# Softmax of the last two attentions: one bias-and-maximum instruction over all keys, one exponential, the mask on GpSimd, and scores issued ahead of the value product

### Which function is being tuned?

```python
# attention 2 (swa_mixer): a window of 128 over the sequence, a learned sink per head
valid = (jnp.abs(q_pos[:, None] - k_pos[None, :]) <= SWA_WINDOW) & (k_pos >= 0) & (k_pos < L)
valid = jnp.concatenate([valid, ctx_valid], 1)          # context keys: all valid
s = jnp.einsum('bqhgd,bkhd->bhgqk', q_b, k_b) * scale
p = softmax_f32(jnp.where(valid, s, NEG_INF), sink_g)   # the sink is one more column, dropped after
return jnp.einsum('bhgqk,bkhd->bqhgd', p, v_b)
...
# attention 3 (na_mixer): a table of relative biases and a mask over the sequence, none over the context
s_lat = jnp.einsum('bjqhd,bjkhd->bhjqk', q_b, k_s) * scale + bias
s_ctx = jnp.einsum('bjqhd,bkhd->bhjqk', q_b, k_c) * scale
p = softmax_f32(jnp.where(valid, jnp.concatenate([s_lat, s_ctx], -1), NEG_INF))
o = jnp.einsum('bhjqk,bjkhd->bjqhd', p[..., :nkey], v_s) + jnp.einsum('bhjqk,bkhd->bjqhd', p[..., nkey:], v_c)
```

### What was edited?

VectorE's `shift` becomes one `tensor_tensor_reduce` over all 512 keys of a head: it adds a bias of both halves (for the context half a stretch of zeros), starts the maximum at the sink (attention 2) or at -3e38 (attention 3), and writes the shifted scores of both halves to SBUF, which frees the score bank. The separate maximum of the context half and the maximum with the sink go. ScalarE then takes one exponential over 512 columns in place of two over 256, with one sum; `norm` adds the sink's exponential in attention 2 and has no sum to form in attention 3. The mask of attention 3 is added by GpSimd, one head at a time, right behind the loads of the next head's table. On TensorE the value product of a pair goes from behind the transposes of odd steps from 5 on to between the scores and the transposes of even steps from 6 on. The zeros of the context half in attention 2 come with the `rope` constant, which grows from 1024 to 1280 columns.

```diff
--- before.py
+++ after.py
@@ -190,7 +190,7 @@
     f[:, 1536:1920] = np.concatenate([near, P + p[:, None] - q[None, :], near], 1)
     f[:, 1920:2048] = (p[:, None] >= p[None, :])
 
-    r = np.zeros((P, 1024), np.float32)
+    r = np.zeros((P, 1280), np.float32)
     t = np.arange(S)
     half = 16
     freqs = 10000.0 ** (-np.arange(half) / half)
@@ -312,7 +312,7 @@
         wq = W(0, 8, S)
         kx, kxs = W(2048, 2, S), W(2560, 2, S)
         wv = W(3072, 2, S)
-        rope = work[:, 10240:11264]
+        rope = work[:, 10240:11520]
 
         nq = W(0, 8, S)
         nk = W(2048, 8, S)
@@ -321,6 +321,15 @@
         pT = X(0, 4, 4, S)
         zbuf = {2: [W(4096 + 512 * i, 512) for i in range(6)], 3: [W(6144 + 512 * i, 512) for i in range(6)]}
         btab = W(9216, 4, 6, GRID_W)
+        no_bias = W(10752, S)
+
+        def score_bias(L, h, qb):
+
+            if L == 2:
+                seg = rope[:, 512:1280].rearrange("p (a b) -> p a b", b=S)
+                return seg[:, 0:3:2] if qb == 0 else seg[:, 1:3]
+            at = 9216 + 384 * (h % 4) + GRID_W * (2 - 2 * qb)
+            return work[:, at:2 * 10752 - at].rearrange("p (a b) -> p a b", a=2)[:, :, 0:S]
 
 
         hc = res[:, 1]
@@ -607,13 +616,13 @@
 
                 for g in range(6):
                     job(f"in3.{g}", 4 if g < 2 else 8 if g < 4 else 6, panel(w_in, g))
-            for n in range(HQ + 4):
+            for n in range(HQ + 5):
                 if n < HQ:
                     job(f"aS{L}.{n}", 2)
+                if n >= 6 and n % 2 == 0:
+                    job(f"aO{L}.{(n - 6) // 2}", 1)
                 if 2 <= n < HQ + 2:
                     job(f"aT{L}.{n - 2}", 2)
-                if n >= 5 and n % 2:
-                    job(f"aO{L}.{(n - 5) // 2}", 1)
             for g in range(2):
                 job(f"out{L}.{g}", 4, panel(w_o, g))
             job(f"rms{L}b", 1)
@@ -701,6 +710,7 @@
         nsq_done = sem("head_squares_ready")
         wroute_in = sem("router_weights_loaded")
         out_done = sem("output_stored")
+        bias_ready = sem("bias_masked")
         dist_in, x_in = sem("distances_loaded"), sem("input_loaded")
         c_sq, c_cent, c_u = sem("ctx_squares"), sem("ctx_scaled"), sem("ctx_modulated")
         c_nsq, c_nrm, c_nsq3, c_nrm3 = (sem(f"ctx_{n}") for n in (
@@ -1373,18 +1383,8 @@
                                 r = mm(B(tiles[d])[:, S * far:S * far + S], q[:, P * qb:P * qb + P], keys)
                                 if far:
                                     r.then_inc(filled[bank_of[tiles[d]]], 1)
-                    if 2 <= n < HQ + 2:
-                        v = n - 2
-                        for d in range(2):
-                            t = T(f"aT{L}.{v}", d)
-                            z = zbuf[L][(2 * v + d) % 6]
-                            pe.wait_ge(soft_p, SB0[L] + 2 * v + d + 1)
-                            o = open_tile(t)
-                            for kb in range(4):
-                                r = pe.transpose(o[:, P * kb:P * kb + P], z[:, P * kb:P * kb + P], ident)
-                            r.then_inc(filled[bank_of[t]], 1)
-                    if n >= 5 and n % 2:
-                        pair = (n - 5) // 2
+                    if n >= 6 and n % 2 == 0:
+                        pair = (n - 6) // 2
                         for v in (2 * pair, 2 * pair + 1):
                             is_moved(pe, T(f"aT{L}.{v}"))
                             is_moved(pe, T(f"aT{L}.{v}", 1))
@@ -1400,6 +1400,16 @@
                                     val = (nv, nvc)[kb // 2][:, kb % 2, 64 * v:64 * v + 64]
                                 calls.append((o[64 * j:64 * j + 64, 0:S], val, pT[:, v % 4, kb], kb == 0, kb == 3))
                         one_tile(t, lambda o: calls)
+                    if 2 <= n < HQ + 2:
+                        v = n - 2
+                        for d in range(2):
+                            t = T(f"aT{L}.{v}", d)
+                            z = zbuf[L][(2 * v + d) % 6]
+                            pe.wait_ge(soft_p, SB0[L] + 2 * v + d + 1)
+                            o = open_tile(t)
+                            for kb in range(4):
+                                r = pe.transpose(o[:, P * kb:P * kb + P], z[:, P * kb:P * kb + P], ident)
+                            r.then_inc(filled[bank_of[t]], 1)
                 for pair in range(HQ // 2):
                     is_moved(pe, T(f"aO{L}.{pair}"))
 
@@ -1797,15 +1807,12 @@
             def attention(L):
                 def exps(q):
                     h, qb = SEQ[q]
-                    tS = T(f"aS{L}.{q // 2}", q % 2)
                     act.wait_ge(soft_z, SB0[L] + q + 1)
                     sm = tiny[:, 16 + 16 * (q % 4):32 + 16 * (q % 4)]
                     z = zbuf[L][q % 6]
-                    f(z[:, S:2 * S], B(tS)[:, S:2 * S], ACT.Exp, bias=sm[:, 4:5],
-                      accum_out=sm[:, 6:7]).then_inc(moved[bank_of[tS]], 1)
                     if L == 2:
                         f(sm[:, 8:9], C("sink", h, 1), ACT.Exp, bias=sm[:, 4:5])
-                    f(z[:, 0:S], z[:, 0:S], ACT.Exp, bias=sm[:, 4:5], accum_out=sm[:, 7:8]).then_inc(soft_e, 1)
+                    f(z, z, ACT.Exp, bias=sm[:, 4:5], accum_out=sm[:, 6:7]).then_inc(soft_e, 1)
 
                 def turned(q):
                     h, qb = SEQ[q]
@@ -2517,32 +2524,24 @@
                             is_filled(dve, T(f"aT{L}.{n - 3}", d))
                         t = T(f"aS{L}.{n}", d)
                         is_filled(dve, t)
-                        r = dve.tensor_reduce(sm[:, d, 0:1], B(t)[:, S:2 * S], AX_X, ALU.max)
-                    step(r)
-                    if L == 2:
-                        step(tt(sm[:, :, 0], sm[:, :, 0], C("sink", h, 2), ALU.max))
-                    elif qb == 0:
-                        for d in range(2):
-                            dve.wait_ge(bias_in[(h + d) % 4], 32 * (h // 4 + 1))
-                        tb = btab[:, h % 4:h % 4 + 2].rearrange("p b j w -> p (b j) w")
-                        step(tt(tb, tb, K("namask").unsqueeze(1).broadcast_to([P, 12, GRID_W]), ALU.add))
+                        if L == 3 and qb == 0:
+                            dve.wait_ge(bias_ready, h + d + 1)
+                        r = dve.tensor_tensor_reduce(
+                            out=zbuf[L][(2 * n + d) % 6].rearrange("p (a b) -> p a b", a=2),
+                            in0=B(t)[:, :].rearrange("p (a b) -> p a b", a=2), in1=score_bias(L, h + d, qb), scale=1.0,
+                            scalar=C("sink", h + d, 1) if L == 2 else -3e38, op0=ALU.add, op1=ALU.max,
+                            accum_out=sm[:, d, 1:2])
+                        r.then_inc(moved[bank_of[t]], 1)
                     for d in range(2):
-                        if L == 2:
-                            bias = rope[:, 512 + S * qb:512 + S * qb + S]
-                        else:
-                            j = 2 - 2 * qb
-                            bias = btab[:, (h + d) % 4, j:j + 4].rearrange("p j w -> p (j w)")
-                        r = dve.tensor_tensor_reduce(
-                            out=zbuf[L][(2 * n + d) % 6][:, 0:S], in0=B(T(f"aS{L}.{n}", d))[:, 0:S], in1=bias, scale=1.0,
-                            scalar=sm[:, d, 0:1], op0=ALU.add, op1=ALU.max, accum_out=sm[:, d, 1:2])
-                    step(r)
+                        is_moved(dve, T(f"aS{L}.{n}", d))
                     ts(sm[:, :, 4], sm[:, :, 1], -1.0, None, ALU.mult).then_inc(soft_z, 2)
 
                 def norm(n):
                     sm = scalars(n)
                     dve.wait_ge(soft_e, SB0[L] + 2 * n + 2)
-                    step(dve.tensor_reduce(sm[:, :, 10], sm[:, :, 6:9 if L == 2 else 8], AX_X, ALU.add))
-                    step(dve.reciprocal(sm[:, :, 11], sm[:, :, 10]))
+                    if L == 2:
+                        step(tt(sm[:, :, 10], sm[:, :, 6], sm[:, :, 8], ALU.add))
+                    step(dve.reciprocal(sm[:, :, 11], sm[:, :, 10 if L == 2 else 6]))
                     for d in range(2):
                         z = zbuf[L][(2 * n + d) % 6]
                         ts(z, z, sm[:, d, 11:12], None, ALU.mult).then_inc(soft_p, 1)
@@ -2606,13 +2605,24 @@
             pool.dma_start(rope, a["rope"]).then_inc(rope_in, 16)
             pool.wait_ge(soft_z, SB0[3])
             rpb = a["na_rpb"]
+            pool.memset(no_bias, 0.0)
+
+            def masked(h):
+                pool.wait_ge(bias_in[h % 4], 32 * (h // 4 + 1))
+                tb = btab[:, h % 4]
+                pool.tensor_tensor(tb, tb, K("namask").unsqueeze(1).broadcast_to([P, 6, GRID_W]), ALU.add)\
+                    .then_inc(bias_ready, 1)
+
             for h in range(HQ):
                 if h >= 4:
-                    pool.wait_ge(soft_z, SB0[3] + 4 * ((h - 4) // 2) + 3 + h % 2)
+                    pool.wait_ge(soft_z, SB0[3] + 4 * ((h - 4) // 2) + 4)
                 for b in range(2):
 
```

(3 more changed lines are left out.)

### What did one profiled run look like?

One profiled execution on the slowest core, in us unless ns is written; L12 is line 12 of the kernel. 1 busy time (PEld: TensorE's weight loads), 2 busy tenths in 40 slices (PEclk: granted clock), 3 DMA queues, 4 the chain that ended last, 5 costly groups with the idle time before them and its releaser, 6 DMA issues.

```text
span 2413.2 us, 28505 instructions
## 1 busy us (share of the span) xinstructions
PE 2146.3 (89%) x11388; PEld 1522.5 (63%) x11388; DVE 830.3 (34%) x1920; ACT 450.4 (19%) x1140; POOL 27.2 (1%) x43
## 2 busy tenths in 40 slices
PE   5999989888997897989888987797999999799999
PEld 3767734464563674866454544585788887468888
DVE  4745454220121367431112232268143015731000
ACT  1222233110000213110001111228100011531000
POOL 0000000000000000000000000000000000200000
PEclk8999999999999999999998999999999999899999
DMA  9989599999999794089989998930277433213420
GB/s 395 411 347 397 219 422 419 421 392 406 420 410 420 308 370 191 1 357 421 420 335 421 415 381 343 381 113 19 102 286 281 172 122 140 68 45 137 150 112 18
DMA packets 94194, 675.05 MB, mean 280 GB/s; under 512 B 10848, under 2 KB 11136, under 8 KB 12528
## 3 DMA queue, kind: packets, MB, share of 16 engines
q1 hardware_dynamic: 91296, 664.84, 68.2%
q0 software_dynamic: 2048, 5.21, 0.8%
q10 hardware_dynamic: 720, 3.18, 0.3%
HBM read 672.14 MB, written 1.05 MB: 279 GB/s over the span
## 4 chain that ended last, share of the span: by engine, by line
PE 69%; DMA 19%; DVE 8%; issue 2%; ACT 1%; SPq 1%; DVEq 0%; ACTq 0%
PE bank L820 68%; DMA ring<-in_moe_w 18%; DMA ring<-in_even_w_in 1%; DVE work L2535 1%; SPq L738 1%; PE bank L1384 1%; ACT work L1502 1%; DVE tiny L2520 0%; DVE work L2548 0%; DVE scratch L2031 0%; DVE work L2528 0%; DVE work L2179 0%; ACT scratch L1502 0%; DVE work L2213 0%; DVE tiny L2185 0%
## 5 line engine op out<-in xcount | busy, mean ns | idle before, releaser
L820 PE MATMUL bank<-u,ring 128*128 128x256 f32 x2912 | 644.7, 383 | 23.2 <-ACT u L1502 11.0
L820 PEld LDWEIGHTS bank<-u,ring 128*128 128x128 f32 x2912 | 559.0, 192 | 105.2 <-issue 27.3
L820 PE MATMUL bank<-ring,work 128*32 128x512 f32 (+2 forms) x2880 | 409.1, 657 | 120.6 <-DMA ring<-in_moe_w 102.2
L820 PEld LDWEIGHTS bank<-ring,work 128*32 128x32 f32 (+2 forms) x2880 | 121.3, 123 | 363.6 <-issue 361.8
L820 PE MATMUL bank<-scratch,ring 128*128 128x256 f32 x1120 | 257.7, 386 | 6.0 <-ACT scratch L1502 6.0
L820 PEld LDWEIGHTS bank<-scratch,ring 128*128 128x128 f32 x1120 | 210.9, 192 | 62.9 <-issue 28.6
L1502 ACT ACTIVATE work<-bank 128x256 f32<-128x256 f32 (+2 forms) x144 | 69.7, 486 | 931.4 <-PE bank L820 742.4
L820 PE MATMUL bank<-work 128*128 128x128 f32 (+4 forms) x1120 | 184.9, 337 | 24.5 <-ACT work L1502 7.0
L820 PEld LDWEIGHTS bank<-work 128*128 128x128 f32 (+2 forms) x1120 | 152.9, 196 | 58.6 <-issue 26.4
L820 PE MATMUL bank<-work,ring 128*128 128x256 f32 x704 | 152.4, 379 | 2.5 <-DVE work L2571 2.5
L820 PEld LDWEIGHTS bank<-work,ring 128*128 128x128 f32 x704 | 133.6, 190 | 21.4 <-issue 3.3
(11 more groups left out here) (248 smaller groups left out, 1665.1 us busy)
## 6 DMA issues: line engine op xcount, KB each, us to landing
ring<-in_moe_w SPq DMA_DIRECT2D x360, 1024.0 KB, 15.3
ring<-in_w_ada_t SPq DMA_DIRECT2D x52, 1024.0 KB, 10.1
ring<-in_w_ada SPq DMA_DIRECT2D x44, 1024.0 KB, 13.1
ring<-in_w_gate_up SPq DMA_DIRECT2D x44, 1024.0 KB, 6.7
ring<-in_w_down SPq DMA_DIRECT2D x23, 1024.0 KB, 6.9
ring<-in_ctx_gate_up SPq DMA_DIRECT2D x22, 1024.0 KB, 17.6
ring<-in_even_w_in SPq DMA_DIRECT2D x14, 1024.0 KB, 12.5
ring<-in_odd_w_in SPq DMA_DIRECT2D x12, 1024.0 KB, 10.2
```

What stands on the lines that cost most here:

```text
L820: return pe.matmul(o, l, r, start=start, stop=stop, skip_group_check=True)
```

### How long did it take before?

| | before |
|---|---|
| median of 3 runs | 2417.3 us (2414.80 to 2417.99) |
| span of the profiled execution | 2413.2 us |
| TensorE matmul busy | 2146.3 us (89%) |
| VectorE busy | 830.3 us (34%) |
| ScalarE busy | 450.4 us (19%) |
| GpSimd busy | 27.2 us (1%) |
| chain that ended last | PE 69%, DMA 19%, DVE 8%, issue 2%, ACT 1% |

### Did it help?

Run time went down by 1.0%.

The changed kernel takes 2390.57 us (median of 4 runs, 2387.05 to 2394.48) against 2416.16 us before: a ratio of 0.9895 (95% interval 0.9881 to 0.9909), 25.6 us less. The profiled run is the slowest of the four, with a span of 2392.7 us against 2413.2; its attention 2 begins 3.3 us later than before (first shift at 1632.18 us against 1628.86). That start differs by execution: in the ten traces of this document it lies between 1626.23 and 1632.18 us.

The account below looks back on a forecast made before the run. The prediction took a loop through VectorE and TensorE to bound both attentions, and TensorE to bound the pair afterwards. Gains of 6 and 17 us made 23, taken as 21 for less overlap at the ends: 2396 us, between 2387 and 2408.

Parts of the forecast that it names:

- a loop bounds the pair of heads and the product leaves it: Both attentions: no engine is busy throughout; scores issued ahead of the value product take it out of the scores-to-scores loop.
- TensorE's clock comes back in attention 3: Attention 3: clock stays near 1.00 as TensorE's idle time shrinks; 50 matmuls 6.28 us busy, against 7.93 at 0.83.
- the shorter softmax as a saving of VectorE's time: Attention 3: with the mask gone too, VectorE's work per pair falls from 7.1 to 5.7 us; ScalarE loses two starts a step.
- The sum: Both attentions: 6 us gained in attention 2 and about 17 in attention 3, together 23 us, taken as 21.
- The pair bound by TensorE: A pair of heads: TensorE's 6.28 us bound it, about 6.7 us with hand-overs; 6 us gained over attention 2's 8 pairs.
- The mask on GpSimd: Attention 3: second head's mask, about 1 us, waits behind two 0.67 us loads; some 0.8 us exposed, about 7.3 us a pair.
- The slow pairs of attention 3: Attention 3: six throttled pairs gain 2.6 us each and two more 0.9 us each, about 17 us.
- strongest way to a slower kernel: Attention 3: GpSimd's mask takes some 5 us a head, TensorE at half clock, 11 us pairs, 2420 us; slower by over 0.2%: 0.03.

### Why was the prediction right, and where its sizes were off?

The main cause of the measured 25.6 us is that the loop from one step's scores to the scores two steps later became shorter in both attentions, by two parts of the change that each do it alone: issuing the next scores ahead of the value product took 16.2 us off the kernel by itself, and the short softmax (one shift and one exponential over 512 columns), with the mask left on VectorE behind the wait for the scores, took off 21.4 us. Between the first shift and the last product the change took 10.6 us off attention 2 and 13.6 us off attention 3. Of the short softmax, VectorE's part and ScalarE's part were not run apart.

*That a loop bounds the pair of heads and the product leaves it* was right. A pair of attention 2 fell from 7.49 us to 6.84 with the new order alone, to 7.11 with the short softmax alone, and to 6.05 with both. With one alone something else binds: VectorE's longer old work in the first case, the product still in the loop in the second. With both, TensorE is busy in all of the pair.

*That TensorE's clock comes back in attention 3* was right, and it is a large part of the gain there. The same 50 matmuls of a pair were busy 7.93 us at a granted clock of 0.83, with stretches at 1.2 GHz, and 6.12 us at 1.00 after. In the trace of before, a pair at 1.00 took 7.91 us from its first maximum to the next pair's (2079.22 to 2087.13 us), and the four behind it took 9.74 to 10.24 us. The prediction's reason was that TensorE's idle time shrinks. It does shrink, from 1.97 us a pair to 1.66, but that this is what holds the clock is not shown: the clock stayed at 1.00 in the changed kernel behind a wait of 2.63 us too. What the runs do show is that the clock is full in the steady pairs with the order alone, with the short softmax alone, and with VectorE's mask alone moved out of the loop.

*The weight of the parts* the prediction did not put in numbers. It took the scores ahead of the product as what changes the loop and the shorter softmax as a saving of VectorE's time, and that was too narrow: run without the new order, the change still took 2398.2 us, 17.3 us below the kernel before. In attention 3 the gains do not add, since more than one part gets the clock back: the order alone took 10.4 us off it, the short softmax with the mask left in the loop 13.6 us and the mask on GpSimd alone 5.2 us, and all three together 13.6 us.

*The sum* was 6 us for attention 2 and 17 for attention 3, 23 in all, and the measured 10.6 and 13.6 make 24. That the totals agree so closely is luck: terms were mis-sized against each other.

- The pair bound by TensorE, put at 6.28 us and 0.4 us of hand-overs, measured 6.05 us with nothing added. That is 0.65 us for each of 8 pairs, about 5 us more gain in attention 2.
- The mask on GpSimd, put at 0.8 us exposed a pair, cost two delays. VectorE waited 1.02 us idle for the second head's mask, because GpSimd adds it only behind two loads for the next pair (1.32 us) and itself takes 1.0 us. Then a scalar instruction of VectorE that takes 0.17 us elsewhere took 1.30 us, until GpSimd's next mask had ended. So the pair took 7.78 us and not 7.3, although the clock was full. The prediction had the first delay and its order of size, and nothing of the second. Its own terms, 6.7 and 0.8 us, make 7.5 us and not the 7.3 that it went on with.
- The slow pairs of attention 3, counted as six, with two more of 8.2 us: in the trace of before five are slow, one takes 7.9 us, and the first two take 6.3 and 7.2 us from first maximum to first maximum.

That GpSimd's mask and not VectorE's own work sets the pair of attention 3 in the changed kernel is shown by two runs. With the mask put back on VectorE, at the head of the step, the pair took 6.54 us and the kernel 2384.3 us. With the mask left on GpSimd, but each pair masked behind its own loads, it took 6.05 us and 2380.7 us. Attention 3 took 55.2 and 52.0 us in them against 61.9 us with the change as it is, so the mask as the change places it gave away 7 to 10 us.

The prediction's strongest way to a slower kernel, a mask of 5 us a head on GpSimd that leaves TensorE at half clock, did not come: the mask took 1.00 to 1.02 us.

On the second delay the Trainium skill has a sentence, in "SBUF — State Buffer", section "Who interferes with whom": VectorE in a mode that uses two ports contends with GpSimd, whoever issues first gets the shared ports for the whole instruction and the other blocks, and an instruction with at most one SBUF input outside those modes does not contend. The traces agree in part: the scalar instruction ended 0.04 us behind GpSimd's add, and the shift, with one input in a bank and one in SBUF, took 0.68 to 0.69 us beside the adds and as long without them. But by the records the scalar instruction began 0.26 us ahead of the add and was yet the one that was held, so who issued first is not shown; nor is it shown by any run here that the scalar instruction ran in such a mode.

### What carries over to other kernels?

Where two engines hand a tile back and forth, find the loop that closes from one tile to the next, and take out of it what does not depend on it: here the product (by its place in the program), the mask (by its place ahead of a wait instead of behind it) and a second pass over the scores each shortened it, until TensorE's own work was the next bound. Test such parts one at a time: the mask alone, left on VectorE but moved out of the loop, gave 12.4 us (95% interval of the ratio: about 7 to 14 us), and moved to GpSimd 4.7 us (3 to 8 us). Work that is handed to another engine takes on that engine's program order, so put it right behind what it needs and not behind what the next round needs.

### What did the runs show of the hardware that was not expected?

A scalar instruction of VectorE over 2 elements per partition took 1.29 to 1.30 us, in place of 0.17 us, while GpSimd ran an add over 384 columns of 1.00 us; with the masks at another place, where it overlapped only the end of an add, it took 0.42 us and ended within 0.03 us of that add (2084.55 + 0.42 against 2083.94 + 1.01). Beside GpSimd's issuing of loads, with no add under way, it took 0.39 us and ended with the last issue (2081.53 + 0.39 against 2079.95 + 1.97).

The granted clock of TensorE did not follow the length of a single wait. Before, it fell to 0.50 in each of the last five pairs of attention 3, within 2 us behind a wait of 1.80 to 2.12 us ahead of transposes. But behind a wait of 1.92 us in the same trace it stayed at 1.00, and so it did in the changed kernel behind one of 2.63 us. The transposes behind these waits, the first two of before and the third of after:

```profile
2083.00 1.09 PE L1384 MATMUL bank<-const,work 128*128 128x128 f32 x8 [1.92 <-DVE work L2548]
...
2100.66 0.66 PE L1384 MATMUL bank<-const,work 128*128 128x128 f32 x4 [1.80 <-DVE work L2548]
```

```profile
2073.76 1.09 PE L1411 MATMUL bank<-const,work 128*128 128x128 f32 x8 [2.63 <-DVE work L2547]
```

From 2082 to 2090 us the clock of the first was 1.00, and from 2070 to 2078 us that of the third. What decides is open.
